# Delta rule: round 2 prepared beside round 1, the pooled product behind z, the output matrix in feature halves, three weight slots released at other points

## What was changed

The products that build round 2's matrices are issued ahead of the z projection instead of inside round 1, with their exponentials and elementwise work. The pooled product follows the z projection directly, instead of standing inside round 2. The output matrix's four units hold 4 feature blocks by 512 columns, in place of 8 by 256: the first two carry the pool half, the last two the delta half. The pool half is multiplied ahead of the relative-bias product. ScalarE and GpSimd split the units at other points. Slot 7 is released behind the last delta product, slots 0 and 1 behind the pool half, where the end of the output matrix released them before.

```diff
-        ..., UB, ZB = ..., (7, 0), (1, 2)
+        ..., UB, ZB = ..., (7, 0), (1, 7)
-        PB = (2, 6)
+        PB = (3, 5)
@@ mix1_before (ahead of the z projection)
             prep_pe(pe, 0, (0, 4))
+            pe.wait_ge(S.kq_ready, 2)
+            prep_pe(pe, 1, (2, 6))
@@ mix1_pe
-                if r == 0:
-                    pe.wait_ge(S.z_ready, 2)
-                else:
-                    pe.wait_ge(S.state_ready, 4)
-                    pe.wait_ge(S.os_ready, 1)
+                if r:
+                    pe.wait_ge(S.state_ready, 3)
...
-                    if (r, li) == (0, 2):
-                        pe.wait_ge(S.kq_ready, 2)
-                        prep_pe(pe, 1, (2, 6))
-                    if (r, li) == (1, 2):
-                        (pooled product, 4 groups)
+                    if (r, li) == (0, 1):
+                        pe.wait_ge(S.z_ready, 2)
+                        pe.wait_ge(S.poolT_ready, 4)
+                    if (r, li) == (1, 1):
+                        pe.wait_ge(S.state_ready, 4)
+                        pe.wait_ge(S.os_ready, 1)
...
+            def out_part(t, half, first):
+                b, tok = 2 + 2 * t + half, slice(t * P, (t + 1) * P)
+                w_ = unit_parts(pe, N_FIRST + half + (0 if first else 2), 4)
+                for k in range(4):
+                    kk = k + 4 if first else k
...
+                    ins = three(pe, bank[b][:, :], (mh1[:, kk, tok], ml1(kk)[:, tok]), [a[:, k, :] for a in w_],
+                                first and k == 0, not first and k == 3)
+                return ins
+            for t in range(TT):
+                for half_ in range(2):
+                    if t + half_ == 2:
+                        pe.wait_ge(S.os_ready, 3)
+                    ins = out_part(t, half_, True)
+            ins.then_inc(S.mix_out, 1)
             rel_pe(pe)
-            for t in range(TT):
-                for half_ in range(2):
-                    out_part(t, half_, (4, 5, 6, 7), True, False)
@@ mix1_act
-            decays(act, 0)
+            for r in range(2):
+                decays(act, r)
             for n in range(2):
                 split_high(act, N_FIRST + n)
             (silu of z)
+            (pooled product scaled to poolT: moved here from round 2)
...
+                    if (r, li) == (0, 1):
+                        (high part of poolT: moved here from the end)
+                split_high(act, N_FIRST + 2 + r)        # behind the last level of each round
@@ mix1_pool
-                if r == 0:
-                    split_low(pool, N_FIRST + 1, False)
-            for n in range(2, len(MIX1_SLOTS)):
-                split_low(pool, N_FIRST + n, False)
+                for n in ((1, 2), (3,))[r]:
+                    split_low(pool, N_FIRST + n, False)
@@ mix1_dve
-            for q in range(2):
-                subtract(0, q, 4 * q)
-            for q in range(2):
-                system(0, q, 4 * q)
+            for r in range(2):
+                for q in range(2):
+                    subtract(r, q, 2 * r + 4 * q)
+            for r in range(2):
+                for q in range(2):
+                    system(r, q, 2 * r + 4 * q)
...
-                    (r == 0: subtract(1, ...) at level 3, system(1, ...) at level 4)
+                    (r == 1, level 3: low part of poolT, moved here from the end)
@@ experts_sync
-            freed = {3: (S.z_proj, 2), 4: (S.z_proj, 2), 5: (S.o_out, 4), 0: (S.mix_out, 4), 1: (S.mix_out, 4),
-                     2: (S.mix_out, 4), 6: (S.mix_out, 4), 7: (S.mix_out, 4)}
+            freed = {3: (S.z_proj, 2), 4: (S.z_proj, 2), 5: (S.o_out, 4), 7: (S.o_out, 4), 0: (S.mix_out, 1),
+                     1: (S.mix_out, 1), 2: (S.mix_out, 5), 6: (S.mix_out, 5)}
-            for n in (3, 4, 5, 0, 1, 2, 6, 7, *range(RING, PAIR * SPE)):
+            for n in (3, 4, 5, 7, 0, 1, 2, 6, *range(RING, PAIR * SPE)):
@@ tensor engine, behind the projections
             rows(8, ZB[:1], S.z_proj)
-            pe.wait_ge(S.norm_sqrt, 1)
+            pe.wait_ge(S.gexp_ready, 3)
             rows(9, ZB[1:], S.z_proj)
+            (pooled product into banks 3 and 5)
```

More of the change, by code:

```diff
@@ L256, in work @@
             return work0[:, W5 * i:W5 * (i + 1)] if i < 12 else ring[:, 5, W5 * (i - 12):W5 * (i - 11)]
-        KB, AB, VB, QB, UB, ZB = (0, 1), 2, (3, 4), (5, 6), (7, 0), (1, 2)
+        KB, AB, VB, QB, UB, ZB = (0, 1), 2, (3, 4), (5, 6), (7, 0), (1, 7)
         CONV_BANK, CONV_ROWS = KB + QB + VB, (4, 6, 0, 2, 8, 10)
         SQB, SQ0 = AB, TT * 16
-        PB = (2, 6)
+        PB = (3, 5)
         KQB = (5, 6)
@@ L485, in mix1_pe @@
                     ins.then_inc(S.o_out, 1)
-            rel_pe(pe)
-            def out_part(t, half, ks, first, last):
+            def out_part(t, half, first):
                 b, tok = 2 + 2 * t + half, slice(t * P, (t + 1) * P)
[L490 to L496, removed]
+                w_ = unit_parts(pe, N_FIRST + half + (0 if first else 2), 4)
+                for k in range(4):
+                    kk = k + 4 if first else k
+                    if t + half == 0 and k % 2 == 0:
+                        pe.wait_ge(S.a_lo, PIECES["mix1"] + ((kk + 4) % DK) // 2 + 1)
+                    ins = three(pe, bank[b][:, :], (mh1[:, kk, tok], ml1(kk)[:, tok]), [a[:, k, :] for a in w_],
+                                first and k == 0, not first and k == 3)
                 return ins
@@ L500, in mix1_pe @@
                 for half_ in range(2):
-                    out_part(t, half_, (4, 5, 6, 7), True, False)
+                    if t + half_ == 2:
+                        pe.wait_ge(S.os_ready, 3)
+                    ins = out_part(t, half_, True)
+            ins.then_inc(S.mix_out, 1)
+            rel_pe(pe)
             for i, t in enumerate((1, 0)):
@@ L509, in mix1_pe @@
                 for half_ in range(2):
-                    out_part(t, half_, (0, 1, 2, 3), False, True).then_inc(S.mix_out, 1)
+                    out_part(t, half_, False).then_inc(S.mix_out, 1)
                     if (t, half_) == (1, 0):
@@ L532, in mix1_act @@
                 act.activation(zs[:, t], bank[b][:, :], ACT.Silu).then_inc(S.z_ready, 1)
+            for i, b in enumerate(PB):
+                act.wait_ge(S.pool_out, i + 1)
+                for g in range(2 * i, 2 * i + 2):
+                    act.activation(poolT[:, g], bank[b][:, (g % 2) * T:(g % 2 + 1) * T], ACT.Copy,
+                                   scale=vec("pool_scale", g)).then_inc(S.poolT_ready, 1)
+            act.wait_ge(S.poolT_ready, 4)
             for r in range(2):
@@ L537, in mix1_act @@
                         act.activation(p1m(q), bank[4 * q][:, 0:W2], ACT.Copy).then_inc(S.p1_copied, 1)
[L538 to L545, removed]
+                    if (r, li) == (0, 1):
+                        for i in range(2):
+                            act.activation(mh1[:, 4 + 2 * i:6 + 2 * i], poolT[:, 2 * i:2 * i + 2], ACT.Copy).then_inc(S.a_hi, 1)
+                split_high(act, N_FIRST + 2 + r)
                 for q in range(2):
@@ L703, in mix1_dve @@
                         dve.tensor_tensor(dec(r, q), dec(r, q), wing(kqs[tile_of(r, q)], 1), ALU.mult).then_inc(S.qkT_ready, 1)
[L704 to L709, removed]
+                    if (r, li) == (1, 3):
+                        dve.wait_ge(S.o_out, 2)
+                        for i in range(2):
+                            dve.wait_ge(S.a_hi, PIECES["mix1"] + i + 1)
+                            dve.tensor_tensor(ml1_pool[:, 2 * i:2 * i + 2], poolT[:, 2 * i:2 * i + 2],
+                                              mh1[:, 4 + 2 * i:6 + 2 * i].bitcast(F32), ALU.subtract).then_inc(S.a_lo, 1)
                 for q in range(2):
@@ L737, in mix1_dve @@
                         dve.tensor_tensor(o, o, bank[6][:, :], ALU.add).then_inc(S.o_used, 1)
[L739 to L742, removed]
             for i, t in enumerate((1, 0)):
@@ L765, in mix1_dve @@
                 for half in range(2):
-                    dve.wait_ge(S.mix_out, 2 * t + half + 1)
+                    dve.wait_ge(S.mix_out, 2 * t + half + 2)
                     part = hres[:, t, half * W5:(half + 1) * W5]
@@ L1049, in mix1_wout @@
                 sp.wait_ge(*mix1_freed[n])
-                load_unit(sp, N_FIRST + n, w_out3[:, :, n * UC:(n + 1) * UC], DK)
+                load_unit(sp, N_FIRST + n, w_out3[:, (4, 4, 0, 0)[n]:(8, 8, 4, 4)[n], (n % 2) * W5:(n % 2 + 1) * W5], 4)
             if 0 in units:
@@ L1066, in build @@
         relb = col(A_HEADS)[0:32, :]
-        bucket = work(0)[0:32, :]
+        bucket = work(2)[0:32, :]
         relrow = work(10)[0:A_HEADS, :]
@@ L1201, in rel_loads @@
             act.dma_start(relb, io["rel_bias_2"]).then_inc(S.rel_in, 16)
-            act.wait_ge(S.lt_ready, 24)
+            act.wait_ge(S.o_out, 3)
             act.dma_start(bucket, cst_in[0:32, where["bucket"][0]:where["bucket"][0] + 2 * T]).then_inc(S.rel_in, 16)
@@ L1213, in second_small_loads @@
```

(16 more changed lines are left out.)

## What the kernel has to compute

```python
def _hybrid_mixer(xn, ...):            # delta rule, both directions, and a pooled branch
    proj = xn @ w_in
    qkv, z, ab, u = jnp.split(proj, ...)
    q, k, v = jnp.split(silu(_centred_dwconv(qkv, conv_w)), 3, axis=-1)
    ...
    o_fwd = _chunk_gated_delta_rule(q, k, v, g_f, beta_f)
    o_bwd = rev(_chunk_gated_delta_rule(rev(q), rev(k), rev(v), rev(g_b), rev(beta_b)))
    o_delta = _rmsnorm(o_fwd + o_bwd, head_norm_w) * silu(z)        # 4 heads of 128
    o_pool = einsum('btgc,gcd->btgd', pooled - ug, pool_w) * pool_scale
    return concatenate([o_delta, o_pool], -1) @ w_out

def _chunk_gated_delta_rule(q, k, v, g, beta):       # chunks of 64 tokens
    decay = exp(g_i - g_j)
    a_mat = I + strictly_lower(beta * (k k^T) * decay)
    u, w = solve_triangular(a_mat, [v * beta, k * beta * exp(g)])
    for chunk:                                       # 4 chunks, one after the other
        v_new = u - w S;  o = (q exp(g)) S + (q k^T * decay) v_new
        S = S * exp(g_last) + (k * exp(g_last - g))^T v_new

def _expert_choice_ffn(xn, ...):   # 16 experts, 32 tokens each, three matrices of 8 MB each
    y = (silu(xg @ w_gate) * (xg @ w_up)) @ w_down
```

## Where the time went without the edit

| | before |
|---|---|
| median of 3 runs | 1545.58 us (1545.07 to 1547.54) |
| the profiled execution's own time | 1546.13 us |
| its span | 1544.3 us |
| TensorE busy | 1141.0 us (74%) |
| VectorE, ScalarE, GpSimd busy | 358.2, 307.3, 306.6 us |
| mean granted TensorE clock | 0.855 |
| shares of the chain that ended last | DMA 54%, TensorE 39%, VectorE 4% |
| issue to landing of an expert weight load (2 MB) | 35.6 to 35.9 us |
| z projection ends, mixer ends, first expert product | 89, 200, 226 us after the span's start |

### One profiled run, no edit

How to read it: one execution, slowest core, us unless ns; L and a number is a source line. 1 busy time by engine, 2 the same in 40 slices (tenths; PEclk the granted TensorE clock), 3 DMA queues, 4 the chain that set the end, 5 groups by cost and what they waited for, 6 DMA issues and landing times.

```text
span 1544.3 us, 19792 instructions
## 1 busy us (share of the span) xinstructions
PE 1141.0 (74%) x8471; PEld 666.9 (43%) x8471; DVE 358.2 (23%) x690; ACT 307.3 (20%) x445; POOL 306.6 (20%) x150
## 2 busy tenths in 40 slices
PE   7979877666666666665665676665669996899997
PEld 6978751211211211121111131121139974899996
DVE  5464541011000000010110010010023534554343
ACT  5733310000000000000000000000035444344341
POOL 6874100000000000000000000000017634266551
PEclk9997969688788777797888877897889977899999
DMA  8521389999999999999999999999994430265530
GB/s 272 164 111 31 75 285 426 427 427 429 429 429 429 428 428 429 428 428 428 428 429 428 430 428 428 429 428 429 428 339 138 149 110 28 90 227 188 190 137 28
DMA packets 96385, 479.32 MB, mean 310 GB/s; under 512 B 9771, under 2 KB 67882, under 8 KB 71754
## 3 DMA queue, kind: packets, MB, share of 16 engines
q1 hardware_dynamic: 94848, 476.28, 76.2%
q10 hardware_dynamic: 1481, 2.24, 1.1%
HBM read 475.88 MB, written 2.62 MB: 310 GB/s over the span
## 4 chain that ended last, share of the span: by engine, by line
DMA 54%; PE 39%; DVE 4%; ACT 1%; issue 1%; POOL 1%; ACTq 0%; SPq 0%; DVEq 0%; POOLq 0%
PE bank L1191 20%; DMA ring<-in_expert_w_gate 19%; DMA ring<-in_expert_w_down 19%; DMA ring<-in_expert_w_up 16%; PE bank L1865 4%; PE bank L944 4%; PE bank L960 1%; PE bank L1380 1%; PE bank L413 1%; PE bank L1361 1%; PE bank L865 0%; PE bank L440 0%; PE bank L436 0%; PE bank L447 0%; PE bank L451 0%
## 5 line engine op out<-in xcount | busy, mean ns | idle before, releaser
L944 PE MATMUL bank<-ring,work 128*32 128x512 f32 x2048 | 320.7, 762 | 199.3 <-DMA ring<-in_expert_w_up 121.6
L1167 POOL TENSOR_TENSOR slot_r<-ring,slot_r 128x1024 fp32r<-128x1024 f32 (+1 forms) x62 | 234.1, 3788 | 156.3 <-ACT slot_r L1145 146.0
L944 PEld LDWEIGHTS bank<-ring,work 128*32 128x32 f32 x2048 | 63.3, 125 | 447.4 <-DMA ring<-in_expert_w_up 206.1
L960 PE MATMUL bank<-ring,work 128*32 128x512 f32 x1024 | 158.8, 754 | 92.6 <-DMA ring<-in_expert_w_down 88.8
L1175 POOL TENSOR_TENSOR slot_r<-ring,slot_r 128x512 fp32r<-128x512 f32 x8 | 10.9, 1388 | 982.1 <-ACT slot_r L1145 969.5
L1191 PE MATMUL bank<-slot_r 128*128 128x256 f32 x1168 | 172.5, 289 | 8.4 <-DVE chan L2148 4.5
L1191 PEld LDWEIGHTS bank<-slot_r 128*128 128x128 f32 x1168 | 159.6, 198 | 10.3 <-DVE chan L2148 4.9
L1191 PE MATMUL bank<-work_r,slot_r 128*128 128x256 f32 x704 | 127.5, 282 | 1.6 <-DVE chan_r L1629 1.6
L998 DVE TENSOR_TENSOR work<-work,bank 128x512 f32<-128x512 f32 x16 | 11.0, 687 | 499.7 <-PE bank L944 499.7
L1145 ACT ACTIVATE slot_r<-ring 128x2048 fp32r<-128x2048 f32 x63 | 118.3, 1902 | 12.4 <-DMA ring<-in_w_in 12.4
L960 PEld LDWEIGHTS bank<-ring,work 128*32 128x32 f32 x1024 | 31.3, 124 | 200.9 <-DMA ring<-in_expert_w_down 143.2
(11 more groups left out here) (360 smaller groups left out, 1101.8 us busy)
## 6 DMA issues: line engine op xcount, KB each, us to landing
ring<-in_expert_w_gate SPq DMA_DIRECT2D x64, 2048.0 KB, 35.6
ring<-in_expert_w_up SPq DMA_DIRECT2D x64, 2048.0 KB, 35.9
ring<-in_expert_w_down SPq DMA_DIRECT2D x64, 2048.0 KB, 35.7
ring<-in_w_in SPq DMA_DIRECT2D x23, 1024.0 KB, 8.2
ring<-in_w_ffn_gate SPq DMA_DIRECT2D x11, 1024.0 KB, 5.3
ring<-in_w_ffn_up SPq DMA_DIRECT2D x11, 1024.0 KB, 5.3
ring<-in_w_ffn_down SPq DMA_DIRECT2D x11, 1024.0 KB, 4.9
ring<-in_w_out SPq DMA_DIRECT2D x8, 1024.0 KB, 5.6
```

The source lines that it names most:

```text
L944: ins = pe.matmul(bank[b][32 * j:32 * j + 32, :], xg[:, 2 * s + kk, a * CAP:(a + 1) * CAP], ring[:, n % RING, kk * FF + j * W5:kk * FF + ( ...
L960: ins = pe.matmul(bank[YB[dh]][32 * q:32 * q + 32, :], hT[:, q * P + 32 * s:q * P + 32 * s + 32], ring[:, n % RING, q * D + dh * W5:q * D ...
L1167: eng.tensor_tensor(ring_r[s][:, at], ring[:, s, at], ring_r[s][:, at.start + UNIT:at.stop + UNIT].bitcast(F32), ALU.subtract).then_inc(S. ...
```

## Expected

Time was bound by how soon TensorE reaches the expert stage, then by expert-weight transfers. Terms of +3.0 and -2.1, -4.0, -1.9, -5.5, -1.2, -2.1 gave -13.8 us; with 1 us allowed, 12.8 less: 1532.8 us, range 1526 to 1540.

## On the chip

Run time went down by 1.1%.

The changed kernel takes 1527.68 us (median of 4 runs, 1525.47 to 1530.53) against 1545.32 us before (4 runs); the ratio is 0.9888 with a 95% interval of 0.9868 to 0.9908. That is 17.6 us less. The profiled execution took 1530.53 us, with a span of 1528.5 us and a mean granted clock of 0.856.

A forecast was written before the change was run, and what follows sets the result against it.

The forecast's parts named there:

- 5.5 us at the end of round 1: Mixer, TensorE behind the long idle: full clock instead of 0.50 through the end of round 1, -5.5 us.
- 1.2 us at the start of round 2: Mixer, first products of round 2: full clock expected there with the idle gone, -1.2 us.
- The wait itself: End of round 1: VectorE's work for round 2 no longer holds the last subtraction (4.55 us), -4.0 us.
- Work moved ahead of round 1: Ahead of round 1: round-2 preparation and pooled product added, less 1 us TensorE waited for the silu of z, +3.0 us.
- 2.1 for the preparation's products: Inside round 1: the preparation for round 2 is removed from there, -2.1 us.
- the slow stretch behind them: End of round 1, behind the idle: products at clock 0.50 were to run at full clock, -5.5 us.
- the output matrix's first pass: Output matrix: first half no longer waits for the bias row's product and the last low-part subtraction, -2.1 us.
- 1.9 for the pooled product: Inside round 2: the pooled product is removed from there, -1.9 us.
- The 1 us set aside for new small waits: Whole change: 1 us allowed for new small waits, leaving 12.8 us less of the 13.8.
- the sum of -13.8 us: Mixer: all terms together, 3.0 - 2.1 - 4.0 - 1.9 - 5.5 - 1.2 - 2.1 us.
- The step that failed: Start of the expert stage: slots full or nearly full at 226 us, so earlier release of 7, 0, 1 brings nothing by itself.
- The sentence behind it: Expert stage: earlier release only keeps the slots from being late when TensorE comes earlier; no size given.

## Looking back

### Why the prediction was right, and where a step of it was wrong

- **The main cause.** The kernel is faster because TensorE reaches the expert stage 14.2 us sooner (156.6 us before, 142.4 us after, from the decay sums' products to the first expert product), and because three slots of the weight ring are released early enough for the expert loads, which decide everything from there on, to make use of it. At the end of the expert stage the gain is 18.8 us: 14.2 us, 3.2 us more inside the stage, and 1.4 us by which this execution was ahead before the change acts. The time fell by 17.6 us, inside the range of 1526 to 1540 us that was forecast with 1532.8 us as its middle.
- **The largest part is the clock.** The prediction said that TensorE idles for 4.55 us at the end of round 1, that the clock falls to 0.50 behind this, and that 5.5 us at the end of round 1 and 1.2 us at the start of round 2 hang on that clock. With eight unread products in the idle time of the old kernel, and nothing else changed, the clock stayed at 1.0, and from there to round 2's first product it took 11.3 us in place of 17.7, 6.3 us less. The kernel took 1539.75 us in place of 1545.17. With the work for round 2 put back into the changed kernel the idle time (4.57 us) and the 0.50 clock came back, and the experts started 9.5 us later. The Trainium skill's page "TensorE: Matmul & The Clock Gate", section "What's actually happening", says that the throttled state is the default and that activity releases it; the run with the unread products agrees. At the start of round 2 the reason given did not hold: with the idle time filled the clock still fell there in the old kernel (0.67 from 130 to 135 us), behind a wait of 1.64 us for GpSimd's masks. It stayed at 1.0 in the changed kernel, where that wait is 1.46 us; why was not tried.
- **The wait itself** was put at 4.0 us. It is 4.2 us: the work back in round 1, with TensorE kept busy, started the experts that much later once the fillers' overrun of 2.45 us is taken off. The prediction put it down to VectorE's work for round 2 and had not seen what made that work long. With GpSimd's 4.5 us subtraction moved elsewhere in the old kernel, the VectorE product that ran beside it fell from 3.31 to 0.42 us and the idle time from 4.55 to 1.66 us. So 2.9 of the 4.55 us were GpSimd's hold on VectorE, and the change takes VectorE's work out of its way. The page "GPSIMD Engine Reference" of the Trainium skill, section "Key points", says that GpSimd shares its SBUF interfaces with VectorE and contends with instructions that have two SBUF inputs; the trace agrees, since the VectorE product with two such inputs was held and a subtraction of the same size, with one of its inputs in PSUM, took 0.41 us under the same GpSimd operation.
- **Work moved ahead of round 1** was put at +3.0 us and cost 2.9. The levels of round 1 gained 5.7 us where 2.1 for the preparation's products and 4.0 for the wait were expected, the slow stretch behind them 6.6 for 5.5, the output matrix's first pass 2.8 for 2.1. The last of these comes from the two timelines alone; no run had only that part changed.
- **Round 2's levels gave less:** 1.9 us, where 1.9 for the pooled product and 1.2 for the clock were expected. TensorE waits there 1.46 us for the first masks and 0.55 us for VectorE, which now also makes the pool half's low part between the levels. The 1 us set aside for new small waits about covers this, and the sum of -13.8 us came out at -14.2.
- **The step that failed: "All eight slots are full or nearly full when TensorE begins ..., so filling slots 7, 0 and 1 earlier brings nothing by itself."** Before the change the last two of the eight loads landed 7.6 and 12.5 us after TensorE had begun at 226.09, and the loads for the first expert's `w_down` stood behind them. TensorE waited 2.16, 2.95 and 1.94 us for these. After the change the last of the eight landed 1.6 us after TensorE's start, and the fourth `w_down` slot was used 20.8 us earlier where TensorE came 15.6 us earlier; the expert stage got 3.2 us shorter. The sentence behind it, that earlier release keeps the slots from being late when TensorE comes earlier, was right and much too weak. With slots 7, 0 and 1 released late again the kernel took 1534.63 us in place of 1527.68, and the expert stage ended 10.1 us later although TensorE entered it at the same time. Without that part, the shorter mixer would have brought 8.7 us at the end of the expert stage, not 18.8.
- **What the range does not show.** With the three slots released late the time, 1534.63 us, would have been inside the forecast range as well. That the forecast held is therefore no evidence for what it said of the slots.
- **From there to the end** the traces differ by up to 9 us (391.9 to 400.8 us for the second block) in kernels whose second block is the same. The changed kernel's profiled execution lost 3.0 us there, its three other runs were 2.6 to 5.1 us faster than the profiled one. What sets this was not tried.

### What to carry to other kernels

Where a stage bound by transfers follows one bound by computing, its start has two conditions, the engine's arrival and the ring's filling; compare the landing of the last prefetch with the engine's arrival (12.5 us late here, without any wait in the first products), and move both conditions, or the later one keeps the gain. A short wait of TensorE is to be priced with the clock of what follows it: an idle time of 4.55 us cost another 6.3 us of slow products here, and unread products in the gap measure that price, if it is read at that place and not from the whole kernel, where the clock can fall elsewhere in one execution and not in the next.

### What the runs showed of the hardware beyond what was expected

- GpSimd's one subtraction over 128x2048 (4.5 us) made a VectorE operation over 128x256 with two SBUF inputs take 3.31 us instead of 0.42, until it ended. In the changed kernel the same meeting takes place beside the z projection (the same product took 4.83 us), where TensorE is busy without a gap.
- With the end-of-round idle time of the old kernel cut to 1.66 us the clock fell to 0.50 all the same. The length of a gap does not decide it: at the beginning of round 1 all eight traces have a TensorE wait of 1.26 us and one of 0.24 to 0.47 us behind it, and the clock fell to 0.50 there in four of them (that same execution is one, 0.53 from 92 to 94 us) and stayed at 1.0 in the other four, the old and the changed kernel's among them. At the end of round 1 the clock fell in all three traces that have the idle time (4.55, 4.57 and 1.66 us), and stayed at 1.0 in the five where it was gone or filled (0.91 us of it left in one).
- A float32 product of 128x256 is two instructions of 0.22 us, so sixteen took 7.17 us of TensorE. A filler that is too long costs what it overruns: 2.6 us.
